# Banded attention with every second inner score item in banks 6 and 7, and the products with values in bank 4

## The diff under test

Odd items of query blocks 1 and 2 with n below 24 write their scores to banks 6 and 7 in place of 2 and 3 (`a_bank`), and each score unit waits for the last earlier item in its own banks (`a_clear`). The product a4 and its copy move from bank 6 to bank 4, where the first transposes (u = 0) of each item go too. So transposes now also wait until the copy of the last product issued before them is done, and a product also waits until the u = 0 copy of the last transposes issued before it is done; `done` keeps both numbers while the list is written. The output projection's first unit waits for the scores of items up to 23 rather than for the last reduction in bank 7. The table `SHIFT` has new numbers in a1 to a4 (items below 28), in the rotary units rq and rr, in four mix units and in the weight splits w and v of the chunks 73 to 82; a few of them are shown, the code is whole.

```diff
-    ("a1", 0): 1.25, ("a1", 1): 0.25, ("a1", 2): 1, ("a1", 3): 1, ("a1", 4): 1, ("a1", 6): 0.25, ("a1", 7): -0.75,
+    ("a1", 0): 1.25, ("a1", 1): 0.25, ("a1", 2): 1, ("a1", 3): 1, ("a1", 6): 0.25, ("a1", 7): -0.75, ("a1", 8): -0.5,
...
-    ("a3", 28): -1.5, ("a3", 29): -1.5, ("a3", 30): -1, ("a3", 31): -1, ("a4", 1): 1, ("a4", 3): 0.5, ("a4", 5): 3.75,
-    ("a4", 7): 2.75, ("a4", 13): 2, ("a4", 15): 1.25, ("a4", 17): 0.5, ("a4", 19): 0.5, ("a4", 21): -1.5,
-    ("a4", 23): -0.5, ("a4", 25): -0.75, ("a4", 27): -1.5, ("a4", 29): -1, ("a4", 31): -1, ("bs", 0, 0): -1,
...
+    ("a4", 1): 1.25, ("a4", 3): 0.5, ("a4", 5): 4.75, ("a4", 7): 2.75, ("a4", 11): 0.75, ("a4", 13): 2,
+    ("a4", 15): 1.25, ("a4", 17): 0.5, ("a4", 19): 0.5, ("a4", 21): -0.25, ("a4", 23): -0.5, ("a4", 25): -0.75,
+    ("a4", 27): -1, ("a4", 29): -1, ("a4", 31): -1, ("bs", 0, 0): -1, ("bs", 0, 1): -1, ("bs", 0, 2): -0.5,
...
@@ -669,6 +670,14 @@
 
         return 5 if n % 2 else 2
 
+    def a_bank(n):
+
+        return 6 if n % 2 and n // 2 % 4 in (1, 2) and n < 24 else 2
+
+    def a_clear(n):
+
+        return max([i + 1 for i in range(n - n % 2 if a_at(n).start else n) if a_bank(i) == a_bank(n)], default=0)
+
     def a_at(n):
 
         if n // 2 % 4 in (1, 2):
@@ -846,7 +855,7 @@
         def o1(every, ts, k):
             base = tiles[ts[0]].base
             if k == 0:
-                p.wait_ge(*{0: ("scev", 48), 8: ("pg", 32), 16: ("mdv", P.misc["nb", 3] + 1)}[base])
+                p.wait_ge(*{0: ("scev", 48), 8: ("pg", 32), 16: ("scev", 96)}[base])
                 for t in every:
                     bank_free(t)
             p.wait_ge("mxl", base + k + 1)
@@ -1019,16 +1028,20 @@
             t.then_inc(sems["tm"], 1)
 
 
+        done = {"a3": 0, "a4": 0}
+
         def a1(n):
             pr, qb, g = n // 8, n // 2 % 4, n % 2
             k0, k1 = max(qb - 1, 0), min(qb + 2, 4)
             p.wait_ge("ropr", 4 + 2 * pr if pr else 2 + g)
-            p.wait_ge("scev", 48 + 2 * (n - 1 if a_at(n).start else n))
+            if a_bank(n) == 6:
+                p.wait_ge("mdv", P.misc["nb", 3] + 1)
+            p.wait_ge("scev", 48 + 2 * a_clear(n))
             q, k = a_slot(2 + 2 * pr + g if pr else 1 + g), a_slot(3 * (pr // 2))
             kk = slice(k0 * 128, k1 * 128)
             rows = [slice(64 * m, 64 * m + 64) for m in range(2)]
             o = a_at(n).start
-            for t in pair3([PS[:, 2 + m, o:o + kk.stop - kk.start] for m in range(2)],
+            for t in pair3([PS[:, a_bank(n) + m, o:o + kk.stop - kk.start] for m in range(2)],
                            [(FR[r, q, c128(qb)], FR[r, q + 1, c128(qb)]) for r in rows],
                            [(FR[r, k, kk], FR[r, k + 1, kk]) for r in rows]):
                 t.then_inc(sems["sc"], 1)
@@ -1037,6 +1050,8 @@
             qb = n // 2 % 4
             nb = min(qb + 2, 4) - max(qb - 1, 0)
             p.wait_ge("a2n", n + 1)
+            done["a3"] = n
+            p.wait_ge("a4", done["a4"])
             for u in range(2):
                 p.wait_ge("a3", 2 * n - 1 + u)
                 for k in range(nb):
@@ -1049,11 +1064,13 @@
             h = 4 * (n // 2 % 2)
             p.wait_ge("a3", 2 * n + 2)
             p.wait_ge("vout", 20)
+            done["a4"] = n // 2 + 1
             p.wait_ge("a4", n // 2)
+            p.wait_ge("a3", 2 * done["a3"] + 1)
             for k in range(nb):
                 for u in range(2):
                     kv = 2 * (pr // 2) + u
-                    t = mm(PS[64 * u:64 * u + 64, 6, 0:256], VA[:, k0 + k, kv * 64:kv * 64 + 64],
+                    t = mm(PS[64 * u:64 * u + 64, 4, 0:256], VA[:, k0 + k, kv * 64:kv * 64 + 64],
                            PT[:, h + 2 * u:h + 2 * u + 2, c128(k)], k == 0, k == nb - 1)
             t.then_inc(sems["ap4"], 1)
 
@@ -1393,7 +1410,7 @@
             pr, qb = n // 8, n // 2 % 4
             p.wait_ge("ap4", n // 2 + 1)
             p.wait_ge("mxl", 16)
-            copy(G[:, 2 * pr:2 * pr + 2, c128(qb)], PS[:, 6, 0:256].rearrange("p (g n) -> p g n", g=2)).then_inc(sems["a4"], 1)
+            copy(G[:, 2 * pr:2 * pr + 2, c128(qb)], PS[:, 4, 0:256].rearrange("p (g n) -> p g n", g=2)).then_inc(sems["a4"], 1)
 
         def tab(n):
             if n == 9:
@@ -1946,7 +1963,7 @@
                 hq = (2 * (pr // 2) + u) * 4 + (pr % 2) * 2 + g
                 p.wait_ge("sc", 48 + 2 * (n + 1 if a_at(n).stop == 256 else n) + u + 1)
                 e.tensor_tensor_reduce(
-                    out=FT[:, 6 + 2 * (n % 3) + u, 0:w], in0=PS[:, 2 + u, a_at(n)], in1=CO[:, mo:mo + w], scale=1.0,
+                    out=FT[:, 6 + 2 * (n % 3) + u, 0:w], in0=PS[:, a_bank(n) + u, a_at(n)], in1=CO[:, mo:mo + w], scale=1.0,
                     scalar=nsk[:, hq:hq + 1], op0=ALU.add, op1=ALU.min, accum_out=a_nm[n % 4][:, u:u + 1]).then_inc(sems["scev"], 1)
 
         def a2(n):
```

More of the change, by code:

```diff
@@ L44 @@
 SHIFT = {
[15 rows of a table removed]
-    ("fmul", 3): -0.5, ("fmul", 4): 0.5, ("fmul", 22): -1, ("fmul", 25): -1, ("fmul", 26): 1.5, ("fmul", 27): 1,
[3 rows of a table removed]
-    ("hs", 7): -1, ("mix", 0): -0.5, ("mix", 1): -0.5, ("mix", 2): 4.5, ("mix", 3): 3, ("mix", 5): 1, ("mix", 6): 0.5,
-    ("mix", 7): 1, ("mix", 14): -1, ("mix", 15): -1, ("mix", 16): 2, ("mix", 17): 2, ("mix", 18): 1.5, ("mix", 19): 2,
-    ("mix", 20): -1, ("mix", 21): -1, ("mix", 22): -1, ("mix", 23): -1, ("mt", 2, 0): 0.5, ("mt", 2, 1): 1.5,
[15 rows of a table removed]
-    ("tab", 3): 1, ("tab", 5): 2, ("tab", 6): -1, ("tab", 8): -0.5, ("tab", 9): -1, ("tab", 10): -0.5,
[48 rows of a table removed]
[16 rows of a table added]
+    ("fmul", 22): -1, ("fmul", 25): -1, ("fmul", 26): 1.5, ("fmul", 27): 1, ("fmul", 28): -0.5, ("gs", 4): -0.5,
[3 rows of a table added]
+    ("mix", 1): -0.5, ("mix", 2): 4.5, ("mix", 3): 3, ("mix", 5): 1, ("mix", 6): 0.5, ("mix", 7): 1, ("mix", 14): -1,
+    ("mix", 15): -1, ("mix", 16): 3, ("mix", 17): 3, ("mix", 18): 1.5, ("mix", 19): 2.5, ("mix", 20): -1,
[16 rows of a table added]
+    ("tab", 0): 0.5, ("tab", 1): 0.5, ("tab", 2): 1, ("tab", 3): 1, ("tab", 5): 2, ("tab", 6): -1, ("tab", 8): -0.5,
[48 rows of a table added]
 }
```

## What the kernel has to compute

```python
    k_band = band(k)
    v_band = band(v).astype(jnp.float32)
    scores = jnp.einsum('bcqhgd,bckhd->bchgqk', q, k_band) * (hd ** -0.5)
...
    scores = jnp.where(mask[None, :, None, None], scores, -jnp.inf)

    sink_l = sink.astype(jnp.float32).reshape(Hkv, G)[None, None, :, :, None]
    m = jnp.maximum(jnp.max(scores, axis=-1), sink_l)
    p = jnp.exp(scores - m[..., None])
    denom = jnp.sum(p, axis=-1) + jnp.exp(sink_l - m)
    out = jnp.einsum('bchgqk,bckhd->bcqhgd', p, v_band)
    out = out / denom.transpose(0, 1, 4, 2, 3)[..., None]
    return out.reshape(B, S, Hq * hd).astype(h.dtype) @ w_out
```

## The kernel as it stood

| | |
|---|---|
| time, median of 3 | 1400.17 us (1399.97 to 1400.24) |
| profiled execution: its time, its span | 1400.31 us, 1398.6 us |
| TensorE matmul busy | 1386.0 us (99%) |
| TensorE weight load busy | 1183.6 us (85%) |
| VectorE, ScalarE, GpSimd busy | 947.5, 710.5, 114.9 us |
| chain that ended last | TensorE 94%, VectorE 3%, ScalarE 1%, DMA 1% |
| granted TensorE clock | 0.9 or more in every slice, mean 0.998 |

### One profiled run, no edit

The page is one execution under the profiler, slowest core; times in us unless marked ns, Lnnn a source line. Parts: engine busy times, 40 slices in busy tenths (PEclk is TensorE's granted clock), DMA queues, the critical chain, the costliest instruction groups (busy, mean ns, idle before and its releaser), DMA issues.

```text
span 1398.6 us, 21066 instructions
## 1 busy us (share of the span) xinstructions
PE 1386.0 (99%) x7982; PEld 1183.6 (85%) x7982; DVE 947.5 (68%) x1957; ACT 710.5 (51%) x1423; POOL 114.9 (8%) x176
## 2 busy tenths in 40 slices
PE   9999999999999999999999999999999999999998
PEld 8877777888888888998899988876688998899987
DVE  6566755575667767983499754779667983488743
ACT  6665543345445353663266543567753653366533
POOL 0011000000000100110111000011100110111000
PEclk9999999999999999999999999999999999999999
DMA  7211121124222122553566423321022553566421
GB/s 256 94 61 61 46 76 55 52 91 124 91 74 78 61 93 96 144 132 106 145 157 170 118 83 120 110 84 54 31 98 90 143 132 106 147 155 168 111 95 68
DMA packets 45555, 146.04 MB, mean 104 GB/s; under 512 B 5456, under 2 KB 8144, under 8 KB 38800
## 3 DMA queue, kind: packets, MB, share of 16 engines
q1 hardware_dynamic: 35232, 126.61, 27.4%
q0 software_dynamic: 9792, 17.83, 7.5%
q10 hardware_dynamic: 432, 0.27, 0.1%
HBM read 139.83 MB, written 2.23 MB: 102 GB/s over the span
## 4 chain that ended last, share of the span: by engine, by line
PE 94%; DVE 3%; ACT 1%; DMA 1%; issue 1%; SPq 0%; POOLq 0%; POOL 0%; DVEq 0%; ACTq 0%
PE PS L752 91%; PE PS L1043 1%; PE PS L771 1%; DMA FT<-FT 0%; DVE FR L1430 0%; DVE FT L1948 0%; DVE FT L1430 0%; DMA FT<-rows 0%; DVE SC L1433 0%; DVE FP L1436 0%; DVE FT L1436 0%; DVE FT L1433 0%; PE PS L1018 0%; SPq L2127 0%; ACT FT L1125 0%
## 5 line engine op out<-in xcount | busy, mean ns | idle before, releaser
L752 PE MATMUL PS<-FR,WH 128*128 128x512 f32 (+1 forms) x1132 | 339.9, 383 | 0.0
L1430 DVE TENSOR_TENSOR WL<-RAW,WH 128x512 fp32r<-128x512 f32 (+1 forms) x452 | 293.0, 673 | 67.4 <-ACT WH L1125 67.0
L752 PE MATMUL PS<-XH,WH 128*128 128x512 f32 (+1 forms) x944 | 334.1, 354 | 0.1
L1125 ACT ACTIVATE WH<-RAW 128x512 fp32r<-128x512 f32 (+1 forms) x452 | 264.8, 613 | 133.4 <-PE PS L752 117.7
L752 PE MATMUL PS<-XH,WL 128*128 128x512 f32 (+1 forms) x944 | 324.6, 344 | 0.0
L752 PE MATMUL PS<-XL,WH 128*128 128x512 f32 (+1 forms) x944 | 323.8, 343 | 0.0
L752 PEld LDWEIGHTS PS<-FR,WH 128*128 128x128 f32 x1132 | 208.4, 188 | 41.4 <-issue 1.5
L752 PE MATMUL PS<-FR,WL 128*128 128x512 f32 (+1 forms) x566 | 215.7, 381 | 0.0
L752 PEld LDWEIGHTS PS<-XH,WH 128*128 128x128 f32 x944 | 178.0, 189 | 24.8 <-issue 5.9
L752 PEld LDWEIGHTS PS<-XH,WL 128*128 128x128 f32 x944 | 178.0, 189 | 21.9
L752 PEld LDWEIGHTS PS<-XL,WH 128*128 128x128 f32 x944 | 178.2, 189 | 19.8 <-issue 1.2
(11 more groups left out here) (154 smaller groups left out, 1818.7 us busy)
## 6 DMA issues: line engine op xcount, KB each, us to landing
RAW<-in_f_in SPq DMA_DIRECT2D x68, 256.0 KB, 5.0
RAW<-in_f_in SPq DMA_DIRECT2D x34, 512.0 KB, 4.2
RAW<-in_w_in SPq DMA_DIRECT2D x12, 1024.0 KB, 4.9
RAW<-in_m_in SPq DMA_DIRECT2D x12, 1024.0 KB, 5.1
RAW<-in_f_oa SPq DMA_DIRECT2D x16, 768.0 KB, 4.5
RAW<-in_f_in SPq DMA_DIRECT2D x10, 1024.0 KB, 4.7
RAW<-in_f_ob SPq DMA_DIRECT2D x16, 640.0 KB, 3.9
RAW<-in_f_in POOLq DMA_DIRECT2D x34, 256.0 KB, 5.5
```

What stands on the lines that cost most here:

```text
L752: return e.matmul(o, l, r, start=start, stop=stop, skip_group_check=True)
L1125: return e.activation(o, i, f, scale=scale) if accum is None else e.activation(o, i, f, scale=scale, accum_out=accum)
L1430: return e.tensor_tensor(o, a, b, op)
```

## Timing with the edit

The kernel needs nearly the same time, 0.34% more.

The change makes the kernel slower, by about a third of a per cent: 1404.85 us (median of 6, 1404.08 to 1405.65) against 1400.05 us (median of 6, 1399.55 to 1400.24) for the kernel before in the same job, a ratio of 1.0034 (95% interval 1.0022 to 1.0047), 4.80 us. The profiled execution has a span of 1402.8 us, where before had 1398.6 us. TensorE's busy time is 1386.0 us as before and the granted clock is 0.999.

The account below looks back on a forecast made before the run. TensorE was taken to bound the changed stage; -0.9 us (score waits) - 1.2 us (better order) + 1.2 us (new bank 4 waits) = -0.9 us gave 1399.3 us, range 1396.8 to 1402.2 us.

Parts of the forecast that it names:

- strongest way to the other side: End of the stage, bank 4: eight of sixteen products pay 0.6 us, only 0.9 us is won; 1404.1 us.
- the count of neighbours: Bank 4: projection matmuls keep most transposes and products apart; two pairs are not, 2 x 0.6 = 1.2 us lost.
- The price: Rows of before: a product lost 0.74 us waiting for a product's copy, 0.53 us waiting for a copy of transposes.
- the 0.9 us that scores waited in before: Inner scores no longer queue for banks 2 and 3 behind each other; TensorE gains back 0.9 us.
- the 1.2 us that a better order was to hide: Attention stage: earlier scores and the new order hide about 1.2 us of the remaining 2.5 us, estimated as half.
- TensorE bounds the stage: Between 880 and 1010 us TensorE is busy 126.61 of 130.00 us; better order can give back 3.39 us at most.

## Looking back

### Why the prediction was wrong

The forecast was 1399.3 us, no change that counts, with 1402.2 us as the upper bound; 1404.85 us was measured. Its strongest way to the other side, 1404.1 us by waits on bank 4, has the right cause. That its number comes so near is in part luck: it put eight waits of 0.6 us, 4.8 us in all, at the end of the stage and kept a gain of 0.9 us, where ten smaller waits came to 4.0 us, 1.41 us of it at the end, and the gain did not come.

- **The main cause of the measured outcome is the bank that transposes and products share.** With everything else of the change in place but scores still in banks 2 and 3, moving the product from bank 6 to bank 4 took the kernel from 4.41 to 8.91 us over before, 4.50 us. In the trace of the full change, transposes wait 2.6 us for copies of products, against none before, and products wait 1.9 us for copies of transposes, against 0.5 us: 4.0 us of the 4.4 us that TensorE's idle time in the attention grew by (from 3.38 to 7.78 us). The Trainium skill (the page "PSUM — Partial Sum Buffer", section "PSUM bank collisions raise a hardware error") says that two engines may not access one bank in the same 32 partitions at once, whichever columns they touch, and that software has to order them; the waits in the code do that, and no run here leaves them out.
- **The step that failed is the count of neighbours.** The prediction took from the profile what one such wait costs, 0.74 us and 0.53 us, and then assumed that projection matmuls would keep all but two of them apart, 1.2 us. There are five transposes and five products that wait in the kernel after and did not before, 4.0 us. The price was somewhat high, 2.6 / 5 = 0.52 us for transposes and 1.4 / 5 = 0.28 us for products; the count was low by a factor of five. The three new waits at the end, at 1007.04, 1007.92 and 1010.02 us of the span, cost 0.57 + 0.26 + 0.58 = 1.41 us; the other seven lie at 942 to 1001 us. The trace of before could have shown the end: transposes (into PS from CO,FT) and products (from VF) follow each other there with no other matmul between them.

```profile
1003.53 0.66 PE L1043 MATMUL PS<-CO,FT 128*128 128x128 f32 x4
1004.12 1.52 PE L752 MATMUL PS<-VF 128*64 128x256 f32 x12
1005.57 0.66 PE L1043 MATMUL PS<-CO,FT 128*128 128x128 f32 x4
```

- **Both gains failed too.** All of the 0.9 us that scores waited in before was booked; 0.4 us of it went, to 0.5 us. And the 1.2 us that a better order was to hide of the other waits did not come: leaving out the new waits on bank 4, they rose by 0.8 us (the wait for the division of the probabilities, for one, from 0.7 to 1.1 us). Term by term, the sum of -0.9 - 1.2 + 1.2 us came out as -0.4 + 0.8 + 4.0 = 4.4 us; the count of neighbours is 2.8 us of that miss, the hoped-for order 2.0 us, the scores 0.5 us.
- **The new order is no gain by itself, which the prediction did not see.** With the new order alone the kernel took 1404.72 us, 4.41 us over before, mostly because scores are issued closer behind each other and wait 4.2 us in five places for banks 2 and 3 to be emptied, where before they waited 0.9 us; the other waits rose by 1.1 us. With the product in bank 4, the second pair of score banks takes 4.11 us off the new order (1409.22 us without it, 1404.85 us with it, each set against the kernel before that was measured beside it); in the old order it is worth 0.17 us, less than the spread of the runs. If it did as much with a product in a bank of its own, which no run shows, new order and score banks together would come to about 4.41 - 4.11 = 0.3 us, next to nothing; the waits of the full change outside bank 4, 0.4 us more than before, say the same. What is left over is the price of the bank that was given up for them.
- **The new order did lower that price.** In the old order, moving the product to bank 4 cost 9.03 us; in the new order, with scores in banks 2 and 3 both times, 4.50 us. In the old order products waited 6.6 us in ten places for copies of transposes, against 1.9 us in six; in the one of 1.45 us the copy stood behind two exponentials in ScalarE's list. So the price of one wait on bank 4 hangs here on what ScalarE has to do ahead of the copy; it is no fixed 0.6 us.
- **What held.** TensorE bounds the stage: every difference among the spans of the six kernels is found again, to within 0.7 us, in its idle time between 880 and 1020 us (3.38 us before, 7.78 us after, 140.00 - 128.21 = 11.79 us with the product in bank 4 alone), and its busy time over the whole span moved by 0.6 us at most (1386.0 to 1386.6 us).

That the sharing costs the same with the score banks in place is argued from the waits, which agree to the tenth with and without them; it is not shown by a run. A kernel with the new order, the score banks and no shared bank was not tried, since no bank is left in this stretch, and neither was a product that shares another bank than 4.

### What to carry to other kernels

Before a second buffer is bought, read in the profile what the lack of it costs: here scores waited 0.9 us in all, so in that order a second pair of banks could hardly give more (it gave 0.17 us), while the bank that it took from the products made two units of one chain take turns with a copy on another engine. A shared accumulator bank is a new dependency in both directions; count in the timeline every place where the two users follow each other with less work between than a copy, its handovers and whatever the copying engine has ahead of it take, rather than assume that a list will keep them apart. And an order that is retuned together with a buffer has to be run without the buffer too, or the buffer's gain is credited with what the order lost.

### What the runs showed of the hardware

A turn of a bank from TensorE to ScalarE and back cost TensorE more than the copy: the 128x256 copy took 0.38 us and TensorE stood still for 0.57 to 0.58 us, with ScalarE idle ahead of the copy. By the times of the lines, 0.04 us of it lie before the copy and 0.15 us behind it.
